# Splitting the sample-state updates of a retention layer into two stretches

### Which function is being tuned?

```python
def trunk(x, ...):
    for layer in range(DEPTH):                       # DEPTH = 2
        x = layer_norm(ALPHA * x + 0.5 * swiglu(x, ...))
        if layer % 2 == 0:
            m, s = retention_mixer(x, pos, ret_states[j], ...)
        else:
            m, cb, h = rglru_mixer(x, conv_states[j], lru_states[j], ...)
        x = layer_norm(ALPHA * x + m)
        x = layer_norm(ALPHA * x + 0.5 * swiglu(x, ...))
# retention, per sample and head; s is 256 x 512 float32
o = scores @ v + (q * q_dec) @ s
s = s * chunk_dec + (k * k_dec).T @ v
```

### Which lines change?

The first 40 states pass from the first retention on at a nominal spacing of 12. The other 24 begin behind the recurrence of chunk 1 of group 0, at the same spacing, with three fresh loads (`sr`) that wait for the last scan. The recurrence's buffers `av`, `sqb`, `ti4` move to the end of `regC`, off the samples' values and onto `uS`, `ubS` and the rotary table. Group 0's recurrence now waits for the stores up to state 39, group 1's for the last ones. The scheduler also places the side engines' share of earlier steps (the `_` units) ahead of a unit that costs TensorE time.

```diff
+PAUSE = 40
+PACE = 12.0
 ...
     def due(self):
         while self.side and self.side[0][0] <= self.now:
             _, _, unit, cost = self.side.pop(0)
+            if cost:
+                self.units += [x[2] for x in self.side if x[2][0].endswith("_") and x[1] < self.steps]
+                self.side = [x for x in self.side if not (x[2][0].endswith("_") and x[1] < self.steps)]
 ...
         self.at(self.now - 0.5, (unit[0] + "_",) + unit[1:])
+        self.steps = self.count
 ...
+        if state and len(state) == HEADS * NSAMP - PAUSE and not halted:
+            o.at(o.now + 2.0, ("sp",))
+            halted, state_at = True, math.inf
 ...
-            if m + 1 < HEADS * NSAMP:
+            if m + 1 < HEADS * NSAMP and m + 1 != PAUSE:
 ...
-            state_at = max(state_at, o.now - 2.5) + 8.0 + wait
+            state_at = max(state_at, o.now - 2.5) + PACE + wait
 ...
+        if kind == "rt" and arg == 5 and g == 0 and c == 1:
+            o.at(end + 24.0, ("sr",))
+            o.at(end + 46.0, ("stc",) + divmod(PAUSE, NSAMP))
+            state_at = end + 54.0
 ...
         off2 = [2816]
+        off4 = [REGC - 22528]
 ...
-        av = carve(regC, off2, [5, CN], F32)
-        sqb = carve(regC, off2, [5, CN], F32)
-        ti4 = carve(regC, off2, [CN], F32)
+        av = carve(regC, off4, [5, CN], F32)
+        sqb = carve(regC, off4, [5, CN], F32)
+        ti4 = carve(regC, off4, [CN], F32)
 ...
-                    if NU <= n + 1 < HEADS * SB:
+                    if NU <= n + 1 < HEADS * SB and not PAUSE <= n + 1 < PAUSE + NU:
                         load_u(n + 1)
-                    if n >= 1:
+                    if n >= 1 and n != PAUSE:
                         store_u(n - 1)
 ...
+                elif kind == "sp":
+                    store_u(PAUSE - 1)
+                elif kind == "sr":
+                    w.wait_ge(SCAN, (0, 1, RC - 1))
+                    for n in range(PAUSE, PAUSE + NU):
+                        load_u(n)
 ...
-                    if g == 0 and c == 0 and n == 0:
-                        for m in range(NU):
-                            w.wait_ge(US[(HEADS * SB - 1 - m) % NU], HEADS * SB - 1 - m)
+                    if c == 0 and n == 0:
+                        last = PAUSE if g == 0 else HEADS * SB
+                        for m in range(last - NU, last):
+                            w.wait_ge(US[m % NU], m)
```

More of the change, by code:

```diff
@@ L317, in __init__ @@
         self.side = []
-        self.count = 0
+        self.count = self.steps = 0
     def at(self, t, unit, cost=0.0):
@@ L366, in schedule @@
     state = [(hd, b) for hd in range(HEADS) for b in range(NSAMP)]
-    heads, state_at = 0, 0.0
+    heads, state_at, halted = 0, 0.0, False
     while at[0] < len(steps[0]) or at[1] < len(steps[1]):
```

### What does the profiler show before the change?

One profiled execution on the slowest core, in us unless ns is written; L12 is line 12 of the kernel. 1 busy time (PEld: TensorE's weight loads), 2 busy tenths in 40 slices (PEclk: granted clock), 3 DMA queues, 4 the chain that ended last, 5 costly groups with the idle time before them and its releaser, 6 DMA issues.

```text
span 3217.1 us, 47892 instructions; the slowest of 8 cores (3190.9 to 3217.1 us)
## 1 busy us (share of the span) xinstructions
PE 2965.0 (92%) x16416; PEld 1382.1 (43%) x16416; DVE 1500.9 (47%) x2556; ACT 1102.3 (34%) x1684; POOL 395.5 (12%) x521
## 2 busy tenths in 40 slices
PE   5998989889998999878999999999999999988997
PEld 2444444434443444333444444444444444434453
DVE  0226465673345236745432354664443245675633
ACT  0213434352223225444321232433322125446432
POOL 1001111100000003223000010100000001314200
PEclk8999999989998789989999999999999999989998
DMA  9775366759899877768874734334344443423351
GB/s 196 184 178 131 99 187 180 190 152 227 225 237 216 233 177 192 188 160 205 217 230 154 224 125 139 110 99 131 132 132 139 143 138 121 148 96 120 117 178 63
DMA packets 173193, 523.86 MB, mean 163 GB/s; under 512 B 19744, under 2 KB 24736, under 8 KB 172704
## 3 DMA queue, kind: packets, MB, share of 16 engines
q1 hardware_dynamic: 106112, 353.80, 32.7%
q0 software_dynamic: 32032, 99.89, 20.0%
q10 hardware_dynamic: 34816, 67.12, 6.6%
HBM read 480.42 MB, written 140.20 MB: 193 GB/s over the span
## 4 chain that ended last, share of the span: by engine, by line
PE 70%; DMA 13%; DVE 7%; issue 5%; ACT 3%; POOL 1%; ACTq 0%; DVEq 0%; another core or an unknown queue 0%; SPq 0%; POOLq 0%
PE ps L782 69%; DMA ret_s<-s_regC 7%; DVE s_xa L1386 3%; DMA wbf<-s_wb 3%; DMA s_xb<-xT 1%; DMA s_regC<-sret 1%; ACT s_reg L1149 1%; ACT L1149 1%; ACT s_regC L1149 1%; DVE s_reg L1389 1%; DVE s_reg L1650 1%; PE ps L786 0%; DVE s_fp L1386 0%; ACT s_xb L1149 0%; DVE s_regC L1389 0%
## 5 line engine op out<-in xcount | busy, mean ns | idle before, releaser
L782 PE MATMUL ps<-s_xb,s_wb 128*128 128x512 bf16 x7296 | 1687.0, 389 | 98.5 <-DMA s_xb<-xT 21.5
L782 PEld LDWEIGHTS ps<-s_xb,s_wb 128*128 128x128 bf16 x7296 | 718.5, 100 | 990.4 <-issue 235.9
L782 PE MATMUL ps<-s_reg,s_wb 128*128 128x512 bf16 x3856 | 885.1, 387 | 39.3 <-DVE s_regC L1389 13.6
L1386 DVE TENSOR_TENSOR s_reg<-ps,s_reg 128x512 bf16<-128x512 f32 x352 | 242.0, 690 | 1031.9 <-PE ps L782 775.2
L1149 ACT ACTIVATE s_reg<-ps 128x512 bf16<-128x512 f32 x520 | 302.6, 595 | 933.9 <-PE ps L782 895.0
L782 PEld LDWEIGHTS ps<-s_reg,s_wb 128*128 128x128 bf16 x3856 | 377.6, 99 | 502.0 <-issue 94.8
L1149 ACT ACTIVATE s_xb<-s_xa 128x512 bf16<-128x512 f32 x192 | 120.5, 629 | 530.7 <-DVE s_xa L1389 424.4
L1718 POOL DMA_DIRECT2D s_wb<-wts x185 | 99.3, 540 | 1234.9 <-PE ps L782 903.1
L1149 ACT ACT_TABLE_LOAD x133 | 170.6, 1283 | 76.9 <-PE ps L782 70.5
L1389 DVE SCALAR_TENSOR_TENSOR s_xa<-ps,s_xa 128x512 f32<-128x512 f32 x128 | 88.0, 687 | 213.2 <-PE ps L782 213.0
L1149 ACT ACTIVATE s_xb<-s_xa,s_ptab 128x512 bf16<-128x512 f32 x160 | 118.7, 805 | 88.1 <-DVE s_xa L1386 88.1
(11 more groups left out here) (108 smaller groups left out, 1628.0 us busy)
## 6 DMA issues: line engine op xcount, KB each, us to landing
s_wb<-wbf SPq DMA_DIRECT2D x433, 512.0 KB, 3.5
s_wb<-wts POOLq DMA_DIRECT2D x177, 512.0 KB, 8.5
wbf<-s_wb SPq DMA_DIRECT2D x177, 512.0 KB, 6.9
s_regC<-sret ACTq DMA_DIRECT2D x64, 512.0 KB, 6.1
ret_s<-s_regC ACTq DMA_DIRECT2D x64, 512.0 KB, 7.8
s_xa<-xT SPq DMA_DIRECT2D x16, 512.0 KB, 10.7
yT<-s_xa SPq DMA_DIRECT2D x16, 512.0 KB, 6.2
s_wb<-wbf SPq DMA_DIRECT2D x12, 416.0 KB, 3.8
```

The costliest lines, as they stand in the source:

```text
L782: return e.matmul(out, lhs, rhs, start=start, stop=stop)
L1386: return e.tensor_tensor(out=out, in0=x, in1=y, op=op)
```

### How long did it take before?

| | |
|---|---|
| time, median of 3 runs | 3199.74 us (3196.71 to 3206.11) |
| profiled execution | 3218.7 us |
| its span, slowest core | 3217.1 us (cores 3190.9 to 3217.1) |
| mean granted TensorE clock of the cores | 0.956 to 0.967 |
| PE busy | 2965.0 us (92%) |
| DVE busy | 1500.9 us (47%) |
| ACT busy | 1102.3 us (34%) |
| POOL busy | 395.5 us (12%) |
| chain that ended last | PE 70%, DMA 13%, DVE 7%, issue 5% |
| DMA over the span | 523.86 MB, mean 163 GB/s |

### What happened to the run time?

New time over old: 0.9867, so faster.

| | before | after |
|---|---|---|
| time, median | 3200.87 us | 3159.76 us |
| ratio to before, 95% interval | | 0.9867 (0.9851 to 0.9883) |
| span of the slowest core, profiled | 3217.1 us | 3154.9 us |
| mean granted clock of the cores | 0.956 to 0.967 | 0.968 to 0.971 |
| chain that ended last | PE 70%, DMA 13% | PE 73%, DMA 9% |

The change made the kernel 41 us faster. One of the four runs, 3422.76 us, was disturbed; it counts in the median of 3159.76 us and not in the ratio.

A forecast was written before the change was run, and what follows sets the result against it. TensorE was taken to bound the kernel, held up by traffic where the states pass. The sum was 3199.7 - 29 (stalls won back) + 7 (24 states' later waits and lost clock) = 3178 us, between 3150 and 3206.

The forecast's parts named there:

- TensorE is held up by traffic there: 700 to 1050 us: TensorE, which bounds the kernel, loses 58 us in full-clock terms where the states pass, with DMA 0.88 and 0.99 busy.
- The change takes 24 of these states out: 700 to 1150 us: of 33 states loaded and 35 stored there, the change removes 24.
- The traffic there: 700 to 1150 us: the states' loads and stores, about 34 MB over 360 us, near 95 GB/s of the 220 moved.
- About half of 58 us back, 29 us: 700 to 1050 us: about half of TensorE's 58 us loss returns, a gain of 29 us.
- the two windows from which it came: 700 to 950 us and 950 to 1050 us: TensorE loses about 32 us and 26 us, 58 us together.
- The half ascribed to weights and layer norms: 700 to 1050 us: the rest of the 58 us, beyond the 29 us expected back, belongs to weights and layer norms.
- 24 x 0.3 us in waits and lost clock, 7 us: About 1530 to 1850 us: the 24 states come back there, each costing 0.3 us, 7 us together; their TensorE work only moves.
- The order of the side units is nothing: Side engines' units: their new order is taken to cost or gain nothing.
- The strongest way to the other side: Behind the recurrence: starved like the first stretch, it loses about 40 us for 29 won, giving 3211 us; no separate chance given.
- The first 40 done near 900 us: First 40 states, spacing 12 for 8: done near 900 us, leaving 900 to 1060 us to the weights.
- The clock of 0.81 between 1050 and 1200 us: 1050 to 1200 us, the profiled core: some of the 0.81 clock may go too; nothing counted for it.

### Why was the prediction right, and where it was mis-sized?

The forecast was 3178 us, between 3150 and 3206, faster. It is 3160 us, ratio 0.9867: a gain of 41 us for the 22 forecast. The direction and the place of the loss were right. Both terms of the sum were too small, and the two errors partly cancelled, which was luck. The count of states taken out of those stages was wrong, and what the prediction called traffic showed itself as ScalarE's waits for the states' own transfers, not as weights that came late.

**Main cause.** In the kernel before, the 64 sample states followed each other so closely that ScalarE stood at their transfers. It loads the next state only when the store issued one state earlier has landed, casts it only when the load has landed, and meanwhile doesn't empty PSUM, where TensorE's results lie, for the weights' matmuls. Between 700 and 1100 us stores of states had 56.9% of the chain that ended last and loads 8.0%, TensorE 24.2% (core 5); in the changed kernel no transfer of a state is on it, and TensorE has 75.9%. The change takes 16 of 34 states out of the two feed-forwards behind the retention and 8 of 30 out of the retention, and sets the others 12.3 us apart for 9.0 in the first of those feed-forwards. Without the states' transfers, all but the first three loads and the last three stores, and all else as before, the kernel took 0.983 of its time: they had cost 54 us. With the split alone, the first 40 states at the old spacing, it took 0.990, 32 us less; the wider spacing brought the other 10 or so. With the traffic of the 24 states put back by copies for which nobody waited before the recurrence, the whole gain was lost (1.007), but these copies crowded more than the states had.

Why so small a change of the spacing does so much can be estimated from the landings. Two states in a row need at least one store's and one load's landing, 8.8 and 6.9 us (medians, 700 to 1150 us, core 5), 15.7 us. At 9.0 us a state there is room for 18.0, at 12.3 us for 24.6. The median landings did not get shorter by the change, 9.4 and 7.8 us. What went are the worst: the stores issued at 956, 979 and 1006 us took 22.7, 26.2 and 18.8 us to land, at the start of the second feed-forward, where the DMA share was 0.99. In the changed kernel the states are paused there.

**"TensorE is held up by traffic there."** Right that the states' transfers do it, and the wait for casts that was named with it (26.3 us between 700 and 1250 us) was gone. ScalarE stood 96.7 us at loads between 700 and 1100 us, core 5, and at none worth the name after. That the states starve the weights is not shown: on that core TensorE waited for no float32 weight tile before the change and 9.5 us for two after it. With the transfers kept, but nobody waiting for their data, the ratio was 0.992: about 26 of the 54 us came back (14 to 38). What became of the other 28 stays open. In that kernel a load still waited for the landing of the last one, ScalarE stood 92.6 us so between 700 and 1100 us (mean of the cores), and loads had 58.0% of the chain (core 5; 44.1% on core 0). The DMA engines were 1.02 busy between 950 and 1050 us there, and crowding makes a landing longer: where two loads could be under way at once, a load took 15.8 us to land for 8.2 (medians, core 0). So the rest can be the wait that was left, the crowding that lengthens it, or both.

The Trainium skill, page "DMA: Bandwidth & Descriptors", section "Anatomy of one DMA — SWDGE (gpsimd) path", says that DMA engines don't wait on semaphores and that such a wait is spent on the sequencer that issues. The trace agrees: where a load waited for the landing of the last one, ScalarE's activations stood 15.86 us behind it. The same page, section "Issuing engines are not separate DMA queues", says that transfers of all issuing engines share 16 DMA engines. The trace agrees here too: float32 weights, issued by GpSimd, landed in 9.1 us (median, 700 to 1100 us, core 0) beside states issued by ScalarE, and in 7.2 us without them. But with the change they took 9.8 us, and TensorE was full from 700 to 950 us: these 2 us a tile are not what had held it up.

**"The change takes 24 of these states out."** Wrong by a third. Between 700 and 1150 us 17 were loaded for 33 and 19 stored for 35: 16 fewer. The other 8 were missing from the retention, where the wider spacing let 22 states pass for 30. The traffic there was also read a little low: 68 transfers of 512 KB are 35.7 MB, 99 GB/s over 360 us, not 95.

**"About half of 58 us back, 29 us."** This is the term that was mis-sized. In the two windows from which it came, 700 to 1050 us on core 5, 13 us of loss were left, so about 44 came back. At the norm of the fourth stage core 0 was 72 us ahead, 15 of it moved work (24 states at 0.64 us of TensorE's time each), so about 57 us of stalls went; 64 in the mean of the cores. Two things were missed. The half ascribed to weights and layer norms was mostly the states': TensorE went to 248.92 of 250 us at clock 1.00 where it had 229.55 at 0.95. And the retention, ahead of the windows counted, gained 9.3 us by the wider spacing. 5 of these are the work of 8 states that moved on; TensorE's wait for VectorE's updates fell from 14.0 to 1.8 us, while its wait for ScalarE rose.

**"24 x 0.3 us in waits and lost clock, 7 us."** Mis-sized too: about 18 us on core 0, 33 given back less 15 of moved work, and 12 in the mean of the cores. Without the second stretch's transfers 25 were given back on core 0 in one profile, so some 8 (6 in the mean) are transfers and the rest comes with the place of the units; the timed ratio was too uncertain (0.979 to 0.991) to settle it.

**"The order of the side units is nothing."** Right: the kernel before with the new order alone took 0.9995 of its time.

**The strongest way to the other side**, a starved second stretch at 3211 us, did not come: TensorE was busy for 296.05 of 300 us at 0.99 there, DMA at 0.72, and most weights are bf16 by then.

**"The first 40 done near 900 us"** was somewhat early. The last of them was cast at 919 us and its store issued at 947 us (core 5), since a nominal spacing of 12 came out at 14.5 us between casts in the retention.

**The clock of 0.81 between 1050 and 1200 us** on the slowest core, for which nothing was counted, was 0.95 after. Cores 4 and 5 alone had the low clock before in the profile, where the other six had 0.99 or 1.00. They gained 51.5 and 72.5 us; but cores 2 and 3, at full clock, gained 53.2 and 59.3, and core 0 gained 38.1. That the change cures it is not shown.

### What carries over to other kernels?

A background stream has a shortest period of its own: add up the landings between one of its items and the next, in the stage where they are longest, and set the spacing with room above that, not by the median over the kernel. Where a DMA is issued by an engine that also evicts PSUM, count each wait ahead of the issue as a stall of the evictions. Put what may wait where the other streams are lightest. Read the chain that ended last in the stretch concerned before thinking of bandwidth: a DMA share of 0.88 went with stalls here and one of 0.94 with none. Count from the trace how many items each stage really holds. When experimenting, keep the transfers' own form and their waits: copies meant to stand for them landed later, made ScalarE stand at their issue, and hid the answer. And read a stage on all cores: on one core the two feed-forwards seemed to differ (22 of 27 us back and 8 of 28), in the mean of eight they hardly did (15 of 25 and 13 of 30).

### What was not expected of the hardware?

With nothing waiting for them, copies of 512 KB from memory to memory took 39.1 us to land (median of 33, 700 to 1100 us) where a load into SBUF issued at the same places took 6.5 us; but copies from SBUF to memory on the same queue took as long then, 41.6 us, so it is not shown that the kind of copy makes it. The issue of such a transfer, without any wait ahead of it, took up to 15.05 us on ScalarE's queue, where no issue took over 1.9 us in the kernel before, and all 68 issues between 700 and 1100 us took 215.5 us for 33.6. With such copies the DMA engines were full (0.97 to 1.02) at 205 to 212 GB/s, while with the plain loads they moved 241 to 243 GB/s at 0.95 to 1.02.
